# Three weight tiles interleaved behind each norm, the third tile's weights split ahead of it into a place of their own

## The edit

Three of the four norms (all but the first of layer 0) get a new start: `linear_start` works three output tiles together over the k-tiles and does the third tile's low-weight products in a last pass. The third tile's high and low weights are made ahead of the norm, during the last output tile before it, in `w_third` and a new `w_third_lo`, and counted by semaphores of their own; the slot's next load waits for that split. The pads of `u` and the window sums of layer 1, which share memory with these places, wait for the tiles' ends.

```diff
+    FIRST_THIRD = tile_in(0) + 2
+    def split_step(n):
+        return 2 if isinstance(n, int) and n - 1 in THIRD and n - 1 != FIRST_THIRD else 1
...
+                w_third_lo = sb("w_third_lo", [P, NK, P], F32R, at=own)
...
+        s_t3hi, s_t3lo = sem("third_hi_ready"), sem("third_lo_ready")
...
# SyncE
-                if not isinstance(n, int) or n >= 2:
+                if isinstance(n, int) and n - 2 in THIRD and n - 2 != FIRST_THIRD:
+                    sp.wait_ge(s_t3lo, THIRD.index(n - 2))
+                elif not isinstance(n, int) or n >= 2:
                     sp.wait_ge(s_wlo, n - 1)
...
# GpSimd
                 if L > 0:
-                    pool.wait_ge(s_lin, tile_in(L))
+                    pool.wait_ge(s_lin, tile_in(L) + 1)
...
                 if L == 0:
                     pool.wait_ge(s_const, 16)
+                else:
+                    pool.wait_ge(s_lin, tile_in(L) + 3)
...
# ScalarE
-                act_e.activation(w[:, 0:nk, :], w_raw[:, 0, 0:nk, :], ACT.Copy).then_inc(s_whi, 1)
+                act_e.activation(w[:, 0:nk, :], w_raw[:, 0, 0:nk, :], ACT.Copy) \
+                    .then_inc(s_whi if n == FIRST_THIRD else s_t3hi, 1)
...
                 if L > 0:
                     norm(2 * L, L, 0)
-
-                hi_third(tile_in(L) + 2, NK, w_third_in)
+                else:
+                    hi_third(tile_in(L) + 2, NK, w_third_in)
...
                 for m in range(N_OUT):
                     N = out + m
+                    if m == N_OUT - 1:
+                        hi_third(up + 2, NK, w_third)
                     act_e.wait_ge(s_lin, N + 1)
...
-                    if g == 0:
-                        hi_third(tile_up(L, g) + 2, NK, w_third)
...
                     for m in range(NK):
                         N = down + m
+                        if m == NK - 1 and g == NG - 1 and not last:
+                            hi_third(tile_in(L + 1) + 2, NK, w_third)
                         act_e.wait_ge(s_lin, N + 1)
...
# VectorE
+            def lo_third(n, nk):
+                dve.wait_ge(s_t3hi, THIRD.index(n))
+                dve.tensor_tensor(w_third_lo[:, 0:nk, :], w_raw[:, 0, 0:nk, :], w_third[:, 0:nk, :].bitcast(F32),
+                                  ALU.subtract).then_inc(s_t3lo, 1)
...
-                    lo(N + 2, n % 2, NK)
+                    if N + 2 not in THIRD[1:]:
+                        lo(N + 2, n % 2, NK)
...
                     N = tile_out(L) + m
                     if m == 0:
                         dve.wait_ge(s_mod, L * N_MOD + 3)
+                    if m == N_OUT - 1:
+                        lo_third(tile_up(L, 0) + 2, NK)
                     residual(N, m % 2, L, 2, m)
                     lo(N + 2, m % 2, NK)
...
                             if isinstance(nxt, int):
-                                lo(nxt + s, s, nk)
+                                if nxt + s not in THIRD:
+                                    lo(nxt + s, s, nk)
...
                     for m in range(NK):
+                        if m == NK - 1 and g == NG - 1 and L + 1 < DEPTH:
+                            lo_third(tile_in(L + 1) + 2, NK)
                         residual(down + m, m % 2, L, 5, m)
...
# TensorE
+            def linear_start(n, nk, rhs_hi, rhs_lo, wait_hi, wait_lo, dst):
+                pe.wait_ge(s_wlo, n + 2)
+                for k in range(nk):
+                    wait_hi(k)
+                    for s in range(2):
+                        product(lin[s], w_hi[:, s, k, :], rhs_hi[:, k, :], k == 0, False)
+                        product(lin[s], w_lo[:, s, k, :], rhs_hi[:, k, :], False, False)
+                    if k == 0:
+                        pe.wait_ge(s_t3hi, THIRD.index(n + 2))
+                    product(dst, w_third[:, k, :], rhs_hi[:, k, :], k == 0, False)
+                    wait_lo(k)
+                    product(dst, w_third[:, k, :], rhs_lo[:, k, :], False, False)
+                    for s in range(2):
+                        ins = product(lin[s], w_hi[:, s, k, :], rhs_lo[:, k, :], False, k == nk - 1)
+                        if k == nk - 1:
+                            ins.then_inc(s_lin, 1)
+                pe.wait_ge(s_t3lo, THIRD.index(n + 2))
+                for k in range(nk):
+                    ins = product(dst, w_third_lo[:, k, :], rhs_hi[:, k, :], False, k == nk - 1)
+                ins.then_inc(s_lin, 1)
...
-                linear_pair(tile_in(L), NK, in_hi, in_lo, *h_wait(2 * L))
                 if L == 0:
+                    linear_pair(tile_in(L), NK, in_hi, in_lo, *h_wait(2 * L))
                     mod_second(0)
-                linear_third(tile_in(L) + 2, NK, in_hi, in_lo, lin[2], w_third_in)
-                if L == 0:
+                    linear_third(tile_in(L) + 2, NK, in_hi, in_lo, lin[2], w_third_in)
                     mod_second(1)
+                else:
+                    pe.wait_ge(s_mod, L * N_MOD + 2)
+                    linear_start(tile_in(L), NK, in_hi, in_lo, *h_wait(2 * L), lin[2])
...
                         pe.wait_ge(s_xupd, upd_out(L) + NK)
-                        linear_pair(base, NK, in_hi, in_lo, *h_wait(2 * L + 1))
-
                         pe.wait_ge(s_mod, L * N_MOD + 5)
-                        linear_third(base + 2, NK, in_hi, in_lo, lin[2], w_third)
+                        linear_start(base, NK, in_hi, in_lo, *h_wait(2 * L + 1), lin[2])
                         linear(base + 3, 1, NK, in_hi, in_lo, lin[3])
```

More of the change, by code:

```diff
@@ L549, in hi @@
                     act_e.wait_ge(s_lin, n - 1)
-                act_e.activation(w_hi[:, s, 0:nk, :], w_raw[:, s, 0:nk, :], ACT.Copy).then_inc(s_whi, 1)
+                act_e.activation(w_hi[:, s, 0:nk, :], w_raw[:, s, 0:nk, :], ACT.Copy).then_inc(s_whi, split_step(n))
             def slot_loads(n, s):
@@ L557, in hi_third @@
                 act_e.wait_ge(s_raw[0], 16 * slot_loads(n, 0))
-                act_e.activation(w[:, 0:nk, :], w_raw[:, 0, 0:nk, :], ACT.Copy).then_inc(s_whi, 1)
+                act_e.activation(w[:, 0:nk, :], w_raw[:, 0, 0:nk, :], ACT.Copy)                     .then_inc(s_whi if n == FIRST_THIRD else s_t3hi, 1)
             def hi_at(base, i, s, nk):
@@ L830, in lo @@
                 dve.wait_ge(s_whi, n + 1)
-                if isinstance(n, int) and n in THIRD:
+                if isinstance(n, int) and n == FIRST_THIRD:
                     dve.wait_ge(s_lin, n - 1)
-                    w = w_third_in if n % PER_LAYER == 2 else w_third
-                    dve.tensor_tensor(w_lo[:, s, 0:nk, :], w_raw[:, s, 0:nk, :], w[:, 0:nk, :].bitcast(F32),
+                    dve.tensor_tensor(w_lo[:, s, 0:nk, :], w_raw[:, s, 0:nk, :], w_third_in[:, 0:nk, :].bitcast(F32),
                                       ALU.subtract).then_inc(s_wlo, 1)
@@ L837, in lo @@
                 dve.tensor_tensor(w_lo[:, s, 0:nk, :], w_raw[:, s, 0:nk, :], w_hi[:, s, 0:nk, :].bitcast(F32),
-                                  ALU.subtract).then_inc(s_wlo, 1)
+                                  ALU.subtract).then_inc(s_wlo, split_step(n))
+            def lo_third(n, nk):
+                dve.wait_ge(s_t3hi, THIRD.index(n))
+                dve.tensor_tensor(w_third_lo[:, 0:nk, :], w_raw[:, 0, 0:nk, :], w_third[:, 0:nk, :].bitcast(F32),
+                                  ALU.subtract).then_inc(s_t3lo, 1)
             def mod_unit(C, k, s, conds=(0, 1)):
```

## The program it belongs to

```python
def trunk_layer(x, cond, ctx_k, ctx_v, p):
    sh1, sc1, gt1, sh2, sc2, gt2 = modulation(cond, p['w_mod'], p['b_mod'])
    h = rms_norm(x, p['norm1_g']) * (1.0 + sc1) + sh1
    q, k, v, u = mixer_projections(h, p['w_in'], ...)     # h @ w_in, 1024 x 1280
    ...                                                   # attention and pooling mixer
    x = x + gt1 * mix                                     # mix = concat @ w_out, 1024 x 1024
    h2 = rms_norm(x, p['norm2_g']) * (1.0 + sc2) + sh2
    x = x + gt2 * conv_ffn(h2, p['w_up'], p['conv_w'], p['conv_b'], p['w_down'])

def conv_ffn(h, w_up, conv_w, conv_b, w_down):
    z = h @ w_up                                          # 1024 x 5632
    zp = jnp.pad(z, ((0, 0), (1, 1), (0, 0)))
    z = zp[:, :-2] * conv_w[0] + zp[:, 1:-1] * conv_w[1] + zp[:, 2:] * conv_w[2] + conv_b
    a, g = jnp.split(z, 2, axis=-1)
    return (jax.nn.silu(a) * g) @ w_down
```

## Where the time went without the edit

| | |
|---|---|
| time, median of 3 runs | 1485.87 us (1483.33 to 1486.97) |
| the profiled execution: time / span | 1485.4 us / 1483.6 us |
| PE busy | 1436.1 us, 97% of the span |
| DVE busy | 896.4 us, 60% |
| ACT busy | 518.3 us, 35% |
| POOL busy | 388.3 us, 26% |
| chain that ended last | PE 89%, DVE 5%, issue 2%, ACT 2%, DMA 1% |
| mean granted TensorE clock | 0.987 of full speed |

### One profiled run, no edit

One profiled execution on the slowest core, in us unless ns is written; L12 is line 12 of the kernel. 1 busy time (PEld: TensorE's weight loads), 2 busy tenths in 40 slices (PEclk: granted clock), 3 DMA queues, 4 the chain that ended last, 5 costly groups with the idle time before them and its releaser, 6 DMA issues.

```text
span 1483.6 us, 25242 instructions
## 1 busy us (share of the span) xinstructions
PE 1436.1 (97%) x10077; PEld 1382.2 (93%) x10077; DVE 896.4 (60%) x1372; ACT 518.3 (35%) x743; POOL 388.3 (26%) x259
## 2 busy tenths in 40 slices
PE   6998899999999999999999989999999999999996
PEld 4888689999999999999999868999999999999996
DVE  3637867898875578784865788249844323444423
ACT  3325772442331123222242577234223112322321
POOL 0145001134431023443214600213433101333310
PEclk9999999999999999999999999999999999999998
DMA  9642004344444334334413200123322222222321
GB/s 340 211 172 74 1 2 129 99 128 129 141 143 127 127 105 150 124 113 138 138 40 86 61 2 1 54 90 103 114 80 82 79 68 72 71 71 80 89 59 71
DMA packets 190718, 147.05 MB, mean 99 GB/s; under 512 B 4256, under 2 KB 178984, under 8 KB 188584
## 3 DMA queue, kind: packets, MB, share of 16 engines
q1 hardware_dynamic: 189440, 145.32, 31.3%
q10 hardware_dynamic: 1192, 0.52, 0.1%
HBM read 142.94 MB, written 2.88 MB: 98 GB/s over the span
## 4 chain that ended last, share of the span: by engine, by line
PE 89%; DVE 5%; issue 2%; ACT 2%; DMA 1%; POOL 0%; SPq 0%; DVEq 0%; ACTq 0%; POOLq 0%
PE pair L1175 71%; PE pair L1192 5%; PE pair L1440 3%; PE pair L1476 3%; PE pair L1453 2%; DVE mod_acc L860 1%; PE pair L1262 1%; DVE w_lo L837 1%; DVE q_st L1006 1%; DMA xin<-in_x_sample_dram 1%; PE pair L1293 1%; PE pair L1245 1%; DVE conv L1119 0%; DVE x L932 0%; DMA mod_acc<-in_w_mod_dram 0%
## 5 line engine op out<-in xcount | busy, mean ns | idle before, releaser
L1175 PE MATMUL pair<-in_hi,w_hi 128*128 128x320 f32 x1792 | 410.5, 310 | 3.3 <-DVE w_lo L837 3.3
L1175 PE MATMUL pair<-in_hi,w_lo 128*128 128x320 f32 x1792 | 408.3, 309 | 0.0
L1175 PE MATMUL pair<-in_lo,w_hi 128*128 128x320 f32 x1792 | 408.3, 309 | 0.0
L1175 PEld LDWEIGHTS pair<-in_hi,w_hi 128*128 128x128 f32 x1792 | 298.9, 188 | 8.9 <-issue 4.3
L1175 PEld LDWEIGHTS pair<-in_hi,w_lo 128*128 128x128 f32 x1792 | 299.6, 188 | 0.0
L1175 PEld LDWEIGHTS pair<-in_lo,w_hi 128*128 128x128 f32 x1792 | 299.5, 188 | 0.0
L1119 DVE SCALAR_TENSOR_TENSOR conv<-pair,vec,conv 128x127 f32<-128x127 f32 x352 | 168.7, 541 | 200.1 <-ACT conv L775 199.9
L529 POOL TENSOR_TENSOR silu_a<-silu_a,conv 128x640 f32<-128x640 f32 x44 | 110.9, 2520 | 562.8 <-DVE conv L1119 562.8
L837 DVE TENSOR_TENSOR w_lo<-w_raw,w_hi 128x1024 fp32r<-128x1024 f32 (+1 forms) x152 | 201.7, 1327 | 62.4 <-ACT w_hi L550 62.1
L550 ACT ACTIVATE w_hi<-w_raw 128x1024 fp32r<-128x1024 f32 (+1 forms) x88 | 103.3, 1174 | 353.9 <-PE pair L1175 322.7
L775 ACT ACTIVATE conv<-pair,vec 128x640 f32<-128x640 f32 x88 | 77.8, 886 | 413.7 <-PE pair L1175 405.8
(11 more groups left out here) (171 smaller groups left out, 1544.9 us busy)
## 6 DMA issues: line engine op xcount, KB each, us to landing
w_raw<-in_w_up_dram SPq DMA_DIRECT2D x88, 512.0 KB, 3.9
mod_raw<-in_w_mod_dram SPq DMA_DIRECT2D x64, 512.0 KB, 4.4
w_raw<-in_w_down_dram SPq DMA_DIRECT2D x32, 704.0 KB, 4.6
w_raw<-in_w_in_dram SPq DMA_DIRECT2D x20, 512.0 KB, 4.0
w_first<-in_w_mod_dram SPq DMA_DIRECT2D x8, 1024.0 KB, 13.8
w_raw<-in_w_out_dram SPq DMA_DIRECT2D x16, 512.0 KB, 4.2
mod_raw<-in_w_mod_dram SPq DMA_DIRECT2D x4, 1024.0 KB, 6.7
mod_acc<-in_w_mod_dram SPq DMA_DIRECT2D x4, 1024.0 KB, 6.4
```

Of the source, the lines that this page charges most:

```text
L1175: ins = pe.matmul(dst[:, a:a + HALF_T], w[:, s, k, :], rhs[:, kk, a:a + HALF_T], start=first and r == 0, stop=last and r == 2)
```

## Forecast, written ahead of the run

Where the change acts, TensorE was taken to set the end. Terms of 6.6 (MLP norms), 1.0 (input projection) and 5.1 us (late residuals) made 12.7 over 1485.9, 1498.5; predicted 1498 us, range 1491 to 1503.

## Timing with the edit

The kernel now needs 1.2% more time.

The changed kernel took 1503.12 us (median of 4 runs, 1502.11 to 1505.21) against 1484.6 us for the kernel before (median of 4): a ratio of 1.0124, 95% interval 1.0106 to 1.0143, or 18.5 us slower. The forecast was 1498 us with a range of 1491 to 1503, so the direction was right and the time lies just above the range.

The account below looks back on a forecast made before the run.

Parts of the forecast that it names:

- Nothing to gain from a third tile: Behind the norms, TensorE waited only 0.2 us for normalised k-tiles; at most 0.3 us of small gaps goes.
- Tiles 0 and 1 end later, and tile 3 hangs on them: Behind the norms: tiles 0 and 1 finish 4.5 us later; +3.3 us per MLP norm, +1 in layer 1's input projection.
- the wait of 1.3 us that it let grow: TensorE's wait for w_lo ahead of tile 3 in the MLP norms, said to grow from 1.3 us to nearly 5.
- The split ahead of the norm holds up the last residual: Third split stands ahead of the last residual in both engines' order: +3.7 us in layer 0, about +1.4 at layer 1's MLP norm.
- Longer idle spells may also bring the lower clock back for some microseconds: TensorE's clock may drop after longer idle; layer 1's norms already showed 0.6 in 4 us stretches; no size in the sum.
- The way to the other side: Load lands in 3.8 us, VectorE reaches tile 3's split by the third tile's end: 1482.5 us; chance of faster 0.05.

## Looking back

### Why the prediction was right in its direction and short by 5 us

The kernel became 18.5 us slower mainly because the third tile, interleaved, lets tiles 0 and 1 end 4.4 us later (layer 0, counted from the norm), and VectorE makes tile 3's weights only behind the convolution of these two: TensorE waits 4.6 us ahead of tile 3 in each layer, where it waited 1.0. With the interleaving left in place and the third split out of the residual's way in the MLP norms, the kernel took 1496.7 us against 1484.5, 12.2 us slower, the clock behind the waits and layer 1's changed input norm included.

*Nothing to gain from a third tile: right.* The prediction said that TensorE does not wait for normalised k-tiles, so interleaving a third tile fills nothing. The two tiles' 12 matmuls of one k-tile take 1.76 us at 0.147 us each, and VectorE brings the next k-tile every 1.84 us (its passes for `in_lo` start at 285.49, 287.33 and 289.17 us). The two rates nearly match already: the wait on this edge was 0.2 us in layer 0's MLP norm, before and after, and the small gaps behind it came to 0.3 us (14.38 us for 96 matmuls that take 14.1 at 0.147).

*Tiles 0 and 1 end later, and tile 3 hangs on them: right, and the main cause.* Interleaved, they share TensorE with 32 matmuls of the third tile ahead of their last one. Their ends set off the convolution, and VectorE comes to tile 3's weights only behind its taps and a modulation pass. The prediction said 3.3 us for each MLP norm and 1 us for layer 1's input projection; the trace has 3.22, 3.50 and 0.72. One reading beside it was off: the wait of 1.3 us that it let grow stands ahead of another tile, and the one ahead of tile 3 was 1.0 us. The sum did not use it. When the third split was out of the residual's way and tile 3's weights were put first in both queues besides, the kernel took 1491.5 us, and the wait appeared ahead of tile 4 (3.4 us): VectorE has 12 us of work up to there, and the new order won back 5 us of the 12 and left 7.

*The split ahead of the norm holds up the last residual: right, close to the size given.* The prediction had +3.7 us in layer 0, where the weight load was taken at its slowest (6.3 us), and +1.4 in layer 1. The load took 5.93 us and 3.70, and the residual was late by 3.35 and 1.42. With the old matmul order behind the MLP norms and this split in place the kernel took 1489.8 us, 5.3 us more than before.

*The step that failed: "Longer idle spells may also bring the lower clock back for some microseconds" stood beside the sum, not in it.* The sum was 12.7 us (1498.6 on 1485.9, where 1498.5 is written), and the stretches it was made for came to 12.2. The clock came on top, 6.7 us in the two profiled executions. In layer 0, with a wait of 3.9 us and one of 4.6 us, TensorE was granted 0.50 of its clock, 1.2 GHz, for nearly 7 us each time, some 6 of them behind the wait, where it had been granted 1.00 in the kernel before; that alone is 2.68 + 2.61 us. Layer 1 has +1.56, -1.64 and +1.44. The mean granted clocks of more executions agree: 0.982 to 0.983 in the changed kernel's four and 0.984 to 0.989 in 21 of the kernel before. From their means, the share given up is 1.78% of some 1502 us after and 1.35% of some 1483 us before: some 7 us more, an estimate.

With small matmuls in the waits the clock at the same two points of layer 0 was 1.00, and with as many as the waits hold the kernel took 1497.6 us against 1486.0 for the kernel before. Ahead of tile 3 the cause is shown: over the seven profiled executions TensorE came out of its wait there (or ahead of tile 4, where the wait had moved on) at 0.50 or fell to it within 1.5 us in all six cases with a wait of 3.4 us or more, and in none of the eight in which the wait was at most 1.0 us or filled. In the norms it is shown in part. In layer 0's the half clock stood nearly 7 us in both kernels with a late residual and not at all with the wait filled, but it also stood some 3 us in both kernels with the residual on time and a wait of 0.6 us, and not in the kernel before with the same wait. Layer 1's input norm is the same code with the same wait of 0.6 us in all the changed kernels, and its half clock lasted some 3 us in one and nearly 7 in the others. So the norms' share (+2.68, +1.56, -1.64) is in part chance, and how large a part stays open.

The Trainium skill, in Advanced Engine Details and Errata, section Clock Domains, says that the array's clock is gated to 1.2 GHz when idle. The 0.50 behind the long waits agrees with it; the low clock in norms whose longest wait was 0.6 us came with TensorE at work on small matmuls.

What the kernel before had to offer for this term was layer 1's input norm: 0.58 over 4 us gives up 1.7 us of full-speed work. At that price four new waits make up to 6.7 us, an estimate, and the sum would have said about 1505.

*The way to the other side* (the load lands early, VectorE reaches the split in time) did not come: the load ended at 278.24 us, behind the last tile's end at 277.2, and VectorE's split for tile 3 ended at 316.4, behind the third tile's end at 311.9.

### What to carry to other kernels

Before more work is interleaved behind a producer, look at whether the consumer waits for it at all; when the two rates match, interleaving only moves the ends of the first results, and whoever hangs on those starts late. Work that is moved "ahead" into an engine's in-order queue must have its inputs by the time the queue gets there, and its load counts with the slowest of its landings, not the median. A new wait of several microseconds on TensorE costs its length and the slow stretch behind it: 12.2 us of lateness came with 6.7 us of lower clock here. Both belong in the sum.

### What the runs showed of the hardware

- At the ends of waits of 3.9 and 4.6 us TensorE's clock fell to 0.50 and stayed there nearly 7 us, some 6 of them behind the wait; behind the second, 17 matmuls of 320 columns came in 4 us instead of some 27. Filled with matmuls of 128 columns, the same points ran at 1.00.
- A norm's small matmuls do not always keep the clock up. Layer 1's MLP norm had 0.59 and 0.56 from 989 to 997 us before the change, with a longest wait of 0.9 us, and 0.89 and 0.68 from 1002 to 1010 us after it, behind a wait of 2.2 us: 1.64 us less for the same work, the other way round than the waits would say.
- The third tile's weight load of 512 KB took 6.3 us before and 5.9 after in layer 0, where it is issued 1 to 2 us behind two modulation loads of the same size, and 3.8 and 3.7 us in layer 1, where those two were issued some 6 us ahead of it. In the run with 17, 9 and twice 20 small matmuls in the waits it took 6.3 and 4.5 us.
